# A fused decoder layer: ScalarE's work from the V tokens to the queries ordered by function, and the gating values normalised behind the second query block

## The edit

`fdt` moves from behind z 0 to behind the first gating block; the GpSimd part of it becomes a step of its own (`tot`) and stays behind the second gating block's product. The Gelu of both gating blocks becomes one instruction, behind z 1 with the squares. The Silu of the fourth x/B block moves into the V tokens, behind the fourth of them; both Silus of C go to z 0. VectorE's normalisation of the gating values (`vnorm`) moves from behind u 1 to behind q 1, and the token transposes `vt` from behind the decay rows to behind the decay matmuls.

```diff
--- before.py
+++ after.py
@@ -146,9 +146,10 @@
 RAW_TURN = [sum(RAW[i] == RAW[n] for i in range(n + 1)) for n in range(NG)]
 
 
-STEPS_AT = {GI["va", 1]: [("vsq",)], GI["z", 0]: [("fdt",)], GI["u", 0]: [("kc", 0), ("kc", 1)], GI["u", 1]: [("vsum",)],
-            GI["q", 0]: [("suffix",)], GATE0: [("rows", 0), ("rows", 1), ("rows", 2), ("vt", 0), ("vt", 1)],
-            GATE0 + 1: [("R", 0), ("R", 1), ("Rs",)], GATE0 + 2: [("mix",), ("xb", 0)]}
+STEPS_AT = {GI["va", 0]: [("fdt",)], GI["va", 1]: [("tot",)], GI["z", 1]: [("vsq",)], GI["u", 0]: [("kc", 0), ("kc", 1)],
+            GI["u", 1]: [("vsum",)], GI["q", 0]: [("suffix",)], GI["q", 1]: [("vnorm",)],
+            GATE0: [("rows", 0), ("rows", 1), ("rows", 2)], GATE0 + 1: [("R", 0), ("R", 1), ("Rs",), ("vt", 0), ("vt", 1)],
+            GATE0 + 2: [("mix",), ("xb", 0)]}
 _gate_steps = [[("st", _j - 1), ("xb", _j)] for _j in range(1, FAR)]
 _gate_steps += [[("st", FAR - 1), ("xb", FAR), ("cb", FAR), ("pool",)], [("xb", FAR + 1), ("cb", FAR + 1)],
                 [("ssdy", FAR), ("xb", NSLOT), ("cb", NSLOT)], [("ssdy", FAR + 1), ("fary",)], [("ssdsy",)], [("sc", 0)],
@@ -1054,6 +1055,8 @@
                 scale = r_col[:, j:j + 1]
                 sig(sc.activation(V[0:r, at, :], prj(job)[0:r, 0:256], ACT.Copy, scale=scale[0:r]), "v_part")
                 sig(sc.activation(fd[0][:, j, :], prj(job)[:, 256:VW], ACT.Copy, scale=scale), prj_free(job))
+                if n == 3:
+                    xbc_silu(3)
 
         def xbc_tap0(b):
             act_e.wait_ge(sem("ext_part"), b + 1)
@@ -1086,12 +1089,11 @@
             prj_filled(act_e, job)
             sig(sc.activation(dst, prj(job)[:, 0:w], func), prj_free(job))
 
-        def va_gelu(b):
-            prj_drained(act_e, ("va", b))
-            sig(sc.activation(va[:, b, :], va[:, b, :], ACT.Gelu_apprx_tanh), "va_act")
-
         def vsq_step():
-            act_e.wait_ge(sem("va_act"), 2)
+            for b in range(2):
+                prj_drained(act_e, ("va", b))
+            sig(sc.activation(va[:, :, :], va[:, :, :], ACT.Gelu_apprx_tanh), "va_act")
+            act_e.wait_ge(sem("va_act"), 1)
             sig(sc.activation(vsq[:, :, :], va[:, :, :], ACT.Square), "va_sq")
 
         def vsum():
@@ -1260,17 +1262,12 @@
                     act_e.wait_ge(sem("sq_halved"), NCH + 1)
                 xbc_tap0(kind[1])
             elif kind[0] == "c":
-                if kind[1] == 0:
-                    xbc_silu(3)
                 c_block(kind[1])
-                if kind[1] == 1:
-                    c_silu(0)
             elif kind[0] == "z":
                 if kind[1] == 0:
+                    c_silu(0)
                     c_silu(1)
                 evacuate(kind, zs[:, kind[1], :], O, ACT.Silu)
-            elif kind[0] == "va":
-                va_gelu(kind[1])
             elif kind[0] == "u":
                 evacuate(kind, u[:, kind[1], :], O, ACT.Gelu_apprx_tanh)
             elif kind[0] == "gate":
@@ -1686,7 +1683,7 @@
             dve.wait_ge(sem("x1_sq"), KD)
             sig(v.tensor_tensor(x1[:, m, :], prj(job)[:, 0:O], x1[:, m, :], ALU.add), prj_free(job))
 
-        steps = {"vsum": va_norm, "fdt": fdt, "suffix": suffix, "rows": rows, "vt": v_tokens, "mix": mix, "R": decay_rows,
+        steps = {"vnorm": va_norm, "fdt": fdt, "suffix": suffix, "rows": rows, "vt": v_tokens, "mix": mix, "R": decay_rows,
                  "Rs": decay_sample, "xb": x_tokens, "cb": decayed_cb, "st": far_state, "ssdsy": ssd_sample, "sc": scores,
                  "tp": turn_probs, "nm": scale_probs, "spv": small_v, "ssc": small_scores, "sprob": small_probs,
                  "stp": small_turn, "dsum": dsum}
@@ -1925,7 +1922,7 @@
             sig(g_.tensor_copy(f_state[:, :, 0, :], up[:, :, UE - FH:UE]), "f_stated")
             sig(g_.tensor_copy(f_state[:, :, 1, :], up[:, :, FH + NQ - FH:FH + NQ]), "f_stated")
 
-        steps = {"xb": near_xw, "fdt": totals}
+        steps = {"xb": near_xw, "tot": totals}
         gp.dma_start(pt_i[:, :], a["page_table"].partition_broadcast(P)).then_inc(sem("ld_pt"), 16)
         for x in (c_ext, p_ext, q_s, q_z):
             sig(g_.memset(x[:, :, :], 0.0), "zeroed")
```

## The computation

```python
def decoder_layer(x, w, pos, past):
    h = rmsnorm(x, w['norm1_g'])
    proj = h @ w['w_in']
    a_uv, pool_in, qkv, f_raw, z, xbc, dt_raw, gate_raw = jnp.split(proj, split_points, axis=-1)
    u, va = jnp.split(jax.nn.gelu(a_uv), 2, axis=-1)
    va = rmsnorm(va, w['cm_norm_g'])
    y_a = u * chunk_spatial_mix(va, w['cm_ws'], w['cm_b']).astype(adt)
    ...
    logf = jax.nn.log_sigmoid((f_raw + w['fox_bf']).astype(f32))
    ...
    xbc_act = jax.nn.silu(causal_dwconv(xbc_ext, w['ssd_conv_w'], w['ssd_conv_b'])).astype(f32)
    dt = jax.nn.softplus((dt_raw + w['ssd_dt_bias']).astype(f32))
    ...
    y_d = rmsnorm(y_s * jax.nn.silu(z.astype(f32)), w['ssd_norm_g']).astype(adt)
    for i, y_i in enumerate((y_a, y_b, y_c, y_d)):
        gate = jax.nn.sigmoid(gate_raw[..., i * D_MODEL:(i + 1) * D_MODEL])
        merged = merged + gate * (y_i.astype(adt) @ w['w_branch'][i])
    x = x + merged @ w['w_out']
    ...
```

## Baseline

| | |
|---|---|
| time, median of 3 runs | 413.59 us (412.98 to 414.96) |
| the profiled execution's own time | 413.46 us |
| span of its slowest core; of all cores | 411.4 us; 406.9 to 411.4 us |
| TensorE matmul busy | 391.9 us, 95% |
| VectorE, ScalarE, GpSimd busy | 183.4, 148.4, 77.1 us |
| chain that ended last | PE 81%, ACT 6%, DMA 5% (all of it the first loads of x), DVE 4% |
| ScalarE's table loads from 45 to 150 us | 11, of 1283 ns each |
| first gating block drained by VectorE | 123.82 to 124.25 us |
| decay rows copied by VectorE | 152.65 to 154.27 us |

### Profiler output for the unedited kernel

One profiled execution on the slowest core, in us unless ns is written; L12 is line 12 of the kernel. 1 busy time (PEld: TensorE's weight loads), 2 busy tenths in 40 slices (PEclk: granted clock), 3 DMA queues, 4 the chain that ended last, 5 costly groups with the idle time before them and its releaser, 6 DMA issues.

```text
span 411.4 us, 8017 instructions; the slowest of 8 cores (406.9 to 411.4 us)
## 1 busy us (share of the span) xinstructions
PE 391.9 (95%) x3255; PEld 376.4 (92%) x3255; DVE 183.4 (45%) x425; ACT 148.4 (36%) x322; POOL 77.1 (19%) x134
## 2 busy tenths in 40 slices
PE   5989899899999899999999999999999999999993
PEld 5879899799999889998788889999999999999993
DVE  1787656488005284143553311423566656630002
ACT  2865414044237923252262315124433332331110
POOL 2350849411003154010000001621000000000001
PEclk9699999999999999999999999999999999999999
DMA  7769510304104674677556447888888888888851
GB/s 162 230 161 291 218 53 1 103 3 153 53 2 163 224 242 142 202 96 245 168 181 197 155 155 233 259 278 300 263 293 278 294 286 285 290 286 289 288 186 53
DMA packets 29035, 79.78 MB, mean 194 GB/s; under 512 B 4836, under 2 KB 11112, under 8 KB 28872
## 3 DMA queue, kind: packets, MB, share of 16 engines
q1 hardware_dynamic: 28568, 78.55, 59.1%
q0 software_dynamic: 288, 0.53, 0.8%
q10 hardware_dynamic: 144, 0.21, 0.1%
HBM read 78.05 MB, written 1.23 MB: 193 GB/s over the span
## 4 chain that ended last, share of the span: by engine, by line
PE 81%; ACT 6%; DMA 5%; DVE 4%; issue 2%; POOLq 0%; SPq 0%; POOL 0%; ACTq 0%
PE ps_pj L577 36%; PE ps_pj L985 10%; PE ps_pj L559 6%; PE ps_pj L560 6%; PE ps_pj L561 6%; DMA x_in<-in_xT 5%; PE ps_aux L565 4%; PE ps_pj L922 3%; PE ps_pj L913 3%; PE ps_y L565 2%; DVE h_lo L1327 2%; ACT h_hi L1030 1%; PE ps_aux L743 1%; PE ps_st L565 1%; ACT sq L1037 1%
## 5 line engine op out<-in xcount | busy, mean ns | idle before, releaser
L577 PE MATMUL ps_pj<-h_own,w_raw 128*128 128x134 f32 (+1 forms) x672 | 84.1, 280 | 2.3 <-ACT zs L1087 1.5
L577 PEld LDWEIGHTS ps_pj<-h_own,w_raw 128*128 128x128 f32 x672 | 79.9, 189 | 5.0 <-issue 4.8
L577 PE MATMUL ps_pj<-h,w_raw 128*128 128x134 f32 x704 | 81.0, 277 | 0.0
L577 PEld LDWEIGHTS ps_pj<-h,w_raw 128*128 128x128 f32 x704 | 80.9, 189 | 0.0
L559 PE MATMUL ps_pj<-h_hi,w_hi 128*128 128x258 f32 (+1 forms) x208 | 62.8, 302 | 8.7 <-DVE h_lo L1327 5.8
L560 PE MATMUL ps_pj<-h_lo,w_hi 128*128 128x258 f32 (+1 forms) x208 | 59.9, 288 | 0.0
L561 PE MATMUL ps_pj<-h_hi,w_lo 128*128 128x258 f32 (+1 forms) x208 | 59.9, 288 | 0.0
L559 PEld LDWEIGHTS ps_pj<-h_hi,w_hi 128*128 128x128 f32 x208 | 40.5, 195 | 11.4 <-issue 6.7
L985 PE MATMUL ps_pj<-acts,w_raw 128*128 128x134 f32 x352 | 40.7, 277 | 0.0
L560 PEld LDWEIGHTS ps_pj<-h_lo,w_hi 128*128 128x128 f32 x208 | 40.6, 195 | 0.1
L1216 ACT ACTIVATE cvt<-up,pv 128x134 f32<-128x134 f32 x44 | 21.9, 499 | 51.4 <-DVE up L1672 51.4
(11 more groups left out here) (274 smaller groups left out, 538.3 us busy)
## 6 DMA issues: line engine op xcount, KB each, us to landing
w_raw<-in_wstream SPq DMA_DIRECT2D x132, 512.0 KB, 4.7
x_in<-in_xT SPq DMA_DIRECT2D x3, 1032.0 KB, 11.0
w_raw<-in_w_v SPq DMA_DIRECT2D x1, 1056.0 KB, 9.0
x_in<-in_xT SPq DMA_DIRECT2D x2, 516.0 KB, 8.4
h_own<-in_x_own SPq DMA_DIRECT2D x1, 600.0 KB, 13.1
cst<-in_cst SPq DMA_DIRECT2D x1, 540.0 KB, 14.0
x<-in_x_own SPq DMA_DIRECT2D x1, 536.0 KB, 6.3
out_y<-h SPq DMA_DIRECT2D x1, 335.0 KB
```

What stands on the lines that cost most here:

```text
L577: last = mm(dst, raw_of(g)[:, k, :], x[:, k, :], start=k == 0, stop=k == KD - 1)
```

## Forecast, written ahead of the run

The prediction took TensorE to bound the changed stretch: 2.4 us gained from two removed waits, 2.6 and 2.2 us lost to added ones, a sum of +2.4 us, so 416.0 us, range 413.7 to 417.6.

## Timing with the edit

Change in run time: +1.1%.

The changed kernel is slower. Its median is 418.43 us (417.59 to 419.42), that of the kernel before, run beside it, 413.77 us; the ratio is 1.0109, with a 95% interval of 1.009 to 1.0128, about 4.5 us.

What follows compares the result with a forecast made beforehand.

Steps and rivals of the forecast that it cites:

- the sign: Whole kernel: slower by over 0.5% given 0.55, within 0.5% 0.38, faster by over 0.5% 0.07.
- The two waits removed: TensorE's waits for ScalarE's second z block drain (1.5 us) and VectorE's pool block drain (0.9 us) go: gain 2.4 us.
- the case in which only the two removed waits count: Decay rows cause no TensorE wait and the split's delay stays under 2 us: the kernel takes 413.0 us.
- The f/dt chain ahead of the weight split: At the second gating block, VectorE's low part comes later; TensorE gets it at about 130.2 us, losing 2.6 us.
- The norm ahead of the decay rows, the token transposes behind the decay matmuls: At the decay matmuls TensorE waits about 0.9 us for decay rows, then 1.3 us for PSUM banks: 2.2 us.
- The sum over a core with a full clock: Over the changed stretch, two removed waits and two added losses, -2.4 + 2.6 + 2.2, make +2.4 us.
- after that TensorE's chain goes on as before: Behind the changed stretch no DMA stands in TensorE's late part, so nothing was expected to absorb the 2.4 us.

## Review

### Why the prediction had the sign right and the size wrong

**The main cause.** The change put TensorE into four new waits (2.1, 0.6, 0.9 and 0.6 us as the trace counts them) for two old ones (1.5 and 0.9 us), and behind the new ones the granted clock of TensorE fell to its lower level on some cores, which cost each of them 1.5 to 1.7 us for every fall. The kernel went from 413.77 to 418.43 us, a ratio of 1.0109, where 416.0 us was forecast, 413.7 to 417.6. With useless matmuls in those waits, and every wait as long as it was, the ratio was 1.0041: 2.8 us of the 4.5 us come from the lowered clock, 1.7 us from the waits.

**The two waits removed: right in the sum, one of them for another reason.** The prediction took 2.4 us for TensorE's waits for the drains of the second z block and of a pool block. On cores with a full clock, the time from the gating values' sum of squares to the first pool block fell from 2.51 to 0.87 us, that from the suffix sums to the turn of the decay rows from 5.19 to 4.10 us: 2.7 us. Alone, with the chain of f and dt behind the weight split and the norm and the token transposes at their old places, the kernel ran 2.6 us faster from the first c block to the first x transpose on all cores, and took 411.71 us against 414.71 us. The forecast put 413.0 us for the case in which only the two removed waits count; its own 2.4 us give 411.2. It also said that the second wait goes because the reciprocal of the gating norm moves behind the second query block. With norm and transposes at their old places the reciprocal stood ahead of the pool drain again, and the wait was gone all the same: ScalarE reached the root of the norm earlier, and the reciprocal started 2.3 us after the sum of squares in place of 6.5 us. So moving the norm was not needed for this gain.

**The f/dt chain ahead of the weight split: right.** Forecast 2.6 us; the second gating block started 6.35 us behind the first c block in place of 4.0, so 2.35 us. The forecast's own terms (0.5, 0.25, 1.28, 0.26 and 2.2 us behind 124.25 us) come to 128.7 us and not 128.9, and with the low part of 1.23 us to 130.0, which is 2.4 us and nearer still. The trace of the slowest core gives the order too: Ln ended at 125.74 us, the last pass on VectorE at 127.91, the low part at 129.04, and TensorE began at 129.10 us. Of this chain 1.28 us is the load of Ln's table between Exp and Ln. ScalarE: Activation LUTs of the Trainium skill gives in "What ACT_TABLE_LOAD costs" 1283 ns for one such load and, with a drain, about 2.66 us for each switch. The trace agrees with the 1283 ns and not with the drain: Ln started at 125.48 us, 1.31 us after Exp had ended at 124.17 us, so the measurement decides for 1.3 us. With the chain alone put behind the split the wait was gone, and the kernel took 416.02 us against 414.71 us, a ratio of 1.0029.

**The norm ahead of the decay rows, the token transposes behind the decay matmuls: right in the sum.** Forecast 2.2 us, 0.9 for the decay rows and 1.3 for the PSUM banks of the transposes. From the turn of the decay rows to the first x transpose a core with a full clock took 11.89 us in place of 9.57, so 2.3 us, and the trace names the three: 0.6 us for the decay rows, 0.9 and 0.6 us for banks that VectorE still read. The first part was 0.3 us too large and the second 0.2 us too small, and the sum is right partly because they offset each other. With norm and transposes alone put back the three waits were gone, and the kernel took 414.45 us against 414.71 us, a ratio of 1.0003.

**The sum over a core with a full clock: right within half a microsecond.** 2.35 - 2.7 + 2.3 is 1.9 us, where the forecast said 2.4. Four of the eight cores showed just that, 39.84 to 39.86 us for a stretch that took 37.85 to 37.96.

**The step that failed: "after that TensorE's chain goes on as before".** It priced a wait at its own length and put what follows it at nothing. The other four cores lost more: three 1.5 to 1.7 us, behind the waits at the decay rows, and one 3.1 us, behind both places. In the slowest core the clock stood at 0.50 from 129.2 to 132.3 us and at 0.55 on the mean from 159.6 to 163.0 us, with TensorE idle for 2.1 us of the 2.2 before the first and for half of the 3.6 us before the second. TensorE: Matmul & The Clock Gate of the Trainium skill describes in "HAM oscillation — how this bites in real kernels" how a wait for loads brings the clock down to half, so that the next matmuls start slow. The trace agrees in kind, 1.00 in the idle stretch and 0.50 behind it; the waits described there are longer than the 2.1 us here, and for this kernel the measurement decides. The same page of the Trainium skill says in "A second HAM failure mode: psum-queue depth-cycling" that short pauses between groups of matmuls that cycle through PSUM banks can make the clock swing as well. The trace agrees in kind: the second fall stands behind three short waits, two of them for PSUM banks. That it is TensorE's idle time that brings the clock down is shown by filling it: with useless matmuls in these waits no core showed a clock below 1.00 in the windows from 124 to 134 and from 150 to 166 us.

**Why falls on half of the cores move the whole time.** The time is that of the slowest of eight cores. In the profiled execution three of eight had one fall and one had two, an average of 1.0 us a core; but the kernel paid 2.8 us, as the time goes by the core that ends last and not by the average. In its span it adds up: it came to the first c block 0.9 us earlier than the slowest core of before (122.74 against 123.62 us), took 5.0 us more to the first x transpose (43.00 against 37.96), and ended 4.1 us later (415.5 against 411.4 us). A fall counts only on a core that is late already: the cores reached the first c block between 118.9 and 122.8 us, and two of the four with a fall, which reached it at 118.9 and 119.7 us, ended at 411.1 and 411.4 us, ahead of the 412.5 us of a core without one. Without its 3.1 us the slowest core would have ended at 412.4 us, and the last of all at 412.5, which is 3.0 us less (an estimate from this one execution).

**What was not settled.** Why one core's clock falls behind a wait and another's does not. The wait for the low part was as long on every core, and its fall was seen on one core of eight in the changed kernel and on five of eight with norm and transposes put back.

### What to carry to other kernels

Where TensorE is the full engine, price a new wait of TensorE twice: its length, and the chance that the clock falls behind it, which here cost 1.0 to 1.7 us a time; with many cores take the bad case, since the slowest one sets the time. When a chain of small steps is moved forward, ask what stood next in line on each engine it runs through: here it was the one 1.2 us pass that TensorE was about to need, and putting that pass first took the whole 2.35 us wait away and brought the ratio from 1.0109 to 1.0029. Take a change of several moves apart as well: moving the norm and the transposes gained nothing here, and without that move, with the pass first, the rest ran at 0.9931. A few useless matmuls in a wait that can't be removed are worth trying, as they took back 2.8 us here.

### What the runs showed of the hardware that was not expected

- On some cores a single wait of 2.1 us, in a stretch where TensorE is otherwise full, was followed by a granted clock of 0.50. The fall behind the decay rows had no single wait above 0.92 us ahead of it: 0.61, 0.92 and 0.63 us within 3.8 us.
- It is not the same from core to core: with equal waits 4 of 8 cores in the changed kernel and 7 of 8 with the chain put behind the split showed a longer time behind the decay rows, by 1.0 to 1.7 us.
- Products of ones by ones, written to a bank that is free, kept the clock up on all eight cores of the profiled execution: ten products, 20 matmul instructions in 2.39 us, and the next block at 1.00.
